# Another order for the first token group of an encoder block, and another last normalisation

### What does this kernel compute?

```python
xn = rms_norm(h, norm1_g)
z = jnp.einsum('bsd,de->bse', xn, w_in)          # 1024 -> 2048
z_a = z[..., :2 * A_WIDTH]                       # u and v, 512 each
z_b = z[..., 2 * A_WIDTH:]                       # a and g, 512 each
y_a = gmlp_spatial_gating(z_a, gmlp_ln_g, gmlp_ln_b, gmlp_w_s, gmlp_b_s)   # u * (W_s LN(gelu v) + b) per 128 tokens
y_b = conformer_conv_module(z_b, conv_w, conv_b, conv_ln_g, conv_ln_b)     # GLU, causal conv of 31 taps, LN, swish
y = jnp.concatenate([y_a, y_b], axis=-1)
h = h + jnp.einsum('bse,ed->bsd', y, w_out)
h = h + swiglu(rms_norm(h, norm2_g), w_gate, w_up, w_down)                  # hidden 2816
return rms_norm(h, final_norm_g)
```

### Which lines change?

In the first group the GLU products come ahead of the products of v: the first GLU pair is computed in two halves of 256 tokens (after two transposed tiles and after four), the second pair follows, then v, then pairs three and four with the halo between. 26 products of the identity with itself, written to a PSUM bank whose contents nobody reads, stand before and between the first three transposes. w_in is laid out and loaded in that order, in pieces of one GLU pair, and the first of them is issued once the second x tile has landed. ScalarE squares a tile ahead of evacuating an earlier one, and takes the copy of the spatial bias later. The spatial weights are loaded, masked and cast, and the convolution's weights built, earlier in the program of their engines. The queue that loads the next four x tiles issues two h stores first and waits for the third GLU pair's weights. ScalarE squares the last two of those x tiles after the first gelu of u. At the end the last tile's factor is a square root on ScalarE and a reciprocal on VectorE instead of a power on GpSimd, and VectorE makes both halves.

```diff
+            sp.dma_start(out=wstf[:], in_=wst_d.rearrange("p (h i) -> p h i", h=4)).then_inc(s["d_wst"], 16)
+            store_h(0, 0)
+            store_h(0, 1)
+            sp.wait_ge(s["d_wb2"], 16)
             sp.wait_ge(s["a_sq1"], 4)
             for k in range(4):
                 load_x(4 + k)
-            store_h(0, 0)
-            store_h(0, 1)
+            store_h(0, 2)
             sp.wait_ge(s["v_gluh"], 1)
             sp.dma_start(out=h_d[:, 0:HALO].rearrange("(k c) t -> c k t", c=128),
                          in_=hsth.rearrange("p (k t) -> p k t", k=4)).then_inc(s["d_hsth"], 16)
-            store_h(0, 2)
             transpose_tile(tile_of(4))
             store_h(0, 3)
...
-            def load_win(q, lo, hi, done):
-                lo, hi = 4096 * q + lo, 4096 * q + hi
+            def load_win(lo, hi, done):
                 gp.dma_start(out=win_f[:, lo:hi], in_=win_d[:, lo:hi]).then_inc(s[done], 16)
 
             gp.memset(half, -0.5).then_inc(s["g_half"], 1)
             gp.wait_ge(s["g_half"], 1)
-            gp.wait_ge(s["d_x0"], 16)
-            load_win(0, 0, 2048, "d_wv0")
             x_rsqrt(0)
-            load_win(0, 2048, 4096, "d_wv1")
+            gp.wait_ge(s["d_x1"], 16)
+            load_win(0, 2048, "d_wb0")
             x_rsqrt(1)
-            load_win(1, 0, 4096, "d_wb0")
+            load_win(2048, 4096, "d_wb1")
             x_rsqrt(2)
-            load_win(2, 0, 4096, "d_wb1")
+            load_win(8192, 10240, "d_wv0")
             x_rsqrt(3)
-            load_win(3, 0, 4096, "d_wu")
+            load_win(10240, 12288, "d_wv1")
             x_rsqrt(4)
+            load_win(4096, 6144, "d_wb2")
+            load_win(6144, 8192, "d_wb3")
+            load_win(12288, 16384, "d_wu")
...
+            def z_b_first(hf):
+
+                pe.wait_ge(s["d_wb0"], 16)
+                bg, ba = ZB_BANKS[0]
+                pe.wait_ge(s["a_T"], 2 * hf + 2)
+                for b, c0 in ((bg, 128), (ba, 0)):
+                    if hf == 0:
+                        wait_bank(b)
+                    for dc in range(8):
+                        ins = pe.matmul(bank(b)[:, 256 * hf:256 * hf + 256], lhsT=win_b[:, 0, dc, c0:c0 + 128],
+                                        rhs=xsT[0][:, dc, 256 * hf:256 * hf + 256], start=(dc == 0), stop=(dc == 7))
+                    if hf == 1:
+                        ins.then_inc(s["p_zb"], 1)
+                        held[b] = (s["v_glu"], 1)
...
+            def keep_warm(n):
+
+                for _ in range(n):
+                    pe.matmul(bank(7), lhsT=identb, rhs=identb.unsqueeze(1).broadcast_to([128, 4, 128]), start=True, stop=True)
...
+            keep_warm(5)
             transposes(0, 0)
+
+            pe.wait_ge(s["d_bs"], 16)
+            pe.matmul(bank(6), lhsT=ones[0:1, :], rhs=bsrow[0:1, :], start=True, stop=True).then_inc(s["p_bs"], 1)
+            held[6] = (s["a_bs"], 1)
+            keep_warm(9)
             transposes(1, 1)
-            z_v_half(0, 0)
+            keep_warm(8)
             transposes(2, 0)
-            z_v_half(1, 0)
+            keep_warm(4)
+            z_b_first(0)
             transposes(3, 1)
-            z_v_half(2, 0)
-            z_v_half(0, 1)
-            z_v_half(1, 1)
+            z_b_first(1)
+            z_b(0, 1)
             transposes(HALO_N, 0, HALO)
-            z_v_half(3, 0)
-            z_v_half(2, 1)
-            z_v_half(3, 1)
+            for hf in range(2):
+                for j in range(4):
+                    z_v_half(j, hf)
+            z_b(0, 2)
+            z_halo()
+            z_b(0, 3)
+
+            pe.wait_ge(s["v_ones"], 1)
+            pe.wait_ge(s["v_wst"], 2)
+            wait_bank(7)
...
             x_square(0)
-            act.wait_ge(s["p_bs"], 1)
-            act.copy(out=bsb, in_=bank(6).rearrange("p (h i) -> p h i", h=4)).then_inc(s["a_bs"], 1)
             x_square(1)
             evacuate(0, 0)
             x_square(2)
+            x_square(3)
             evacuate(1, 1)
-            x_square(3)
             evacuate(2, 0)
+            evacuate(3, 1)
             act.wait_ge(s["d_xh"], 16)
             square(xh[0:HALO, :], HALO, ss1[0:HALO, HALO_N:HALO_N + 1], "a_sq1", HALO_N + 1)
-            evacuate(3, 1)
+            act.wait_ge(s["p_bs"], 1)
+            act.copy(out=bsb, in_=bank(6).rearrange("p (h i) -> p h i", h=4)).then_inc(s["a_bs"], 1)
+            tanh(glu_of(0, 0), ZB_BANKS[0][0])
+            tanh(glu_of(0, 1), ZB_BANKS[1][0])
             evacuate(HALO_N, 0, HALO)
...
-                    for k in range(4):
-                        if k == 2:
-                            act.wait_ge(s["p_zh"], 1)
-                            act.activation(out=sigh, in_=bank(6, 128), func=AF.Tanh, scale=0.5).then_inc(s["a_thh"], 1)
-                        tanh(glu_of(0, k), ZB_BANKS[k][0])
-                        if k >= 2:
-                            x_square(2 * k)
-                            x_square(2 * k + 1)
+                    tanh(glu_of(0, 2), ZB_BANKS[2][0])
+                    act.wait_ge(s["p_zh"], 1)
+                    act.activation(out=sigh, in_=bank(6, 128), func=AF.Tanh, scale=0.5).then_inc(s["a_thh"], 1)
+                    tanh(glu_of(0, 3), ZB_BANKS[3][0])
+                    x_square(4)
+                    x_square(5)
...
+                    if i == 0 and h == 0:
+                        x_square(6)
+                        x_square(7)
...
+                if j == 2:
+                    act.wait_ge(s["a_sq3"], 1)
+                    act.activation(out=std, in_=ss3[:, 0:1], func=AF.Sqrt, scale=1.0).then_inc(s["a_std"], 1)
                 y_square(NT - 4 + j)
-            act.wait_ge(s["v_og"], 1)
-            act.wait_ge(s["g_r3"], NT)
-            act.activation(out=ot[3][:, 512:1024], in_=ot[3][:, 512:1024], func=AF.Identity,
-                           scale=r3[:, NT - 1:NT]).then_inc(s["a_oh"], 1)
-            act.wait_ge(s["a_oh"], 1)
+            act.wait_ge(s["a_lh"], 1)
+            act.wait_ge(s["v_eps"], 1)
+            act.wait_ge(s["a_std"], 1)
+            act.activation(out=std, in_=ss3h, func=AF.Sqrt, scale=1.0, bias=ss3e).then_inc(s["a_std"], 1)
+            act.wait_ge(s["v_out"], NT + 1)
             act.dma_start(out=y_v[:, NT - 1, 512:1024], in_=ot[3][:, 512:1024]).then_inc(s["d_yh"], 16)
...
             def output_last():
-
                 t = NT - 1
-                dve.wait_ge(s["d_y3"], 16 * (t // 4))
+                dve.wait_ge(s["a_sq3"], NT)
+                dve.tensor_scalar(out=ss3e, in0=ss3[:, t:t + 1], scalar1=RMS_EPS, scalar2=1.0, op0=ALU.add,
+                                  op1=ALU.mult).then_inc(s["v_eps"], 1)
+                output(NT - 2)
+                dve.wait_ge(s["a_std"], 2)
+                dve.reciprocal(out=r3[:, t:t + 1], in_=std).then_inc(s["v_r3"], 1)
+                dve.wait_ge(s["v_r3"], 1)
                 dve.wait_ge(s["v_lh"], 1)
                 dve.wait_ge(s["v_acc"], FINAL + NT)
-                for hf in (1, 0):
-                    dve.tensor_tensor(out=ot[3][:, 512 * hf:512 * hf + 512], in0=xres[:, t, 512 * hf:512 * hf + 512],
-                                      in1=g3row[:, 512 * hf:512 * hf + 512], op=ALU.mult).then_inc(s["v_og"], 1)
-                output(NT - 2)
-                dve.wait_ge(s["g_r3"], NT)
-                dve.wait_ge(s["v_og"], 2)
-                dve.tensor_scalar(out=ot[3][:, 0:512], in0=ot[3][:, 0:512], scalar1=r3[:, t:t + 1], scalar2=1.0,
-                                  op0=ALU.mult, op1=ALU.mult).then_inc(s["v_out"], 1)
+                dve.wait_ge(s["d_y3"], 16 * (t // 4))
+                for lo in (0, 512):
+                    dve.scalar_tensor_tensor(out=ot[3][:, lo:lo + 512], in0=xres[:, t, lo:lo + 512], scalar=r3[:, t:t + 1],
+                                             in1=g3row[:, lo:lo + 512], op0=ALU.mult, op1=ALU.mult).then_inc(s["v_out"], 1)
...
             xs_tile(0)
-            xs_tile(1)
             dve.tensor_copy(out=grow[:], in_=bank(4, 1024)).then_inc(s["v_grow"], 1)
             dve.wait_ge(s["v_grow"], 1)
+            xs_tile(1)
             xs_tile(2)
             xs_tile(3)
+
+            id_b = cpk[:, C_ID32:C_ID32 + 32].unsqueeze(1).broadcast_to([128, 16 * QUADS, 32])
+            cw_b = cpk[:, C_CWQ:C_CWQ + 16 * QUADS].unsqueeze(2).broadcast_to([128, 16 * QUADS, 32])
+            dve.scalar_tensor_tensor(out=cw[:], in0=cw_b, scalar=0.5, in1=id_b, op0=ALU.mult, op1=ALU.mult).then_inc(
+                s["v_cw"], 1)
             dve.wait_ge(s["g_r1"], HALO_N + 1)
             scale_xs(HALO_N, xh[0:HALO, :], r1[0:HALO, HALO_N:HALO_N + 1], HALO)
+            glu(glu_of(0, 0), ZB_BANKS[0][1])
+            glu(glu_of(0, 1), ZB_BANKS[1][1])
+            dve.wait_ge(s["d_wst"], 16)
+            dve.memset(wstf[64:128, :, 0:64], 0.0).then_inc(s["v_wst"], 1)
+            dve.wait_ge(s["v_wst"], 1)
+            dve.tensor_copy(out=wsT[:], in_=wstf).then_inc(s["v_wst"], 1)
             for i in range(NG):
```

(91 more changed lines are left out.)

14 lines of the change are left out of this document (3 added, 11 removed).

### What did one profiled run look like?

How to read it: one execution, slowest core, us unless ns; L and a number is a source line. 1 busy time by engine, 2 the same in 40 slices (tenths; PEclk the granted TensorE clock), 3 DMA queues, 4 the chain that set the end, 5 groups by cost and what they waited for, 6 DMA issues and landing times.

```text
span 709.9 us, 11019 instructions; the slowest of 8 cores (702.9 to 709.9 us)
## 1 busy us (share of the span) xinstructions
PE 681.6 (96%) x3632; PEld 317.5 (45%) x3696; DVE 308.5 (43%) x371; ACT 183.3 (26%) x301; POOL 96.2 (14%) x216
## 2 busy tenths in 40 slices
PE   4998999999999999999999999999999999999995
PEld 1543544543544544444444444444444444444442
DVE  2477266265464254523323233233333333356535
ACT  4442553553353341111111111111111111123213
POOL 2322233233202310100100000100010000011102
PEclk9999999999999999999999999999999999999998
DMA  8988994397179754391640000730016300022212
GB/s 193 180 209 148 139 230 78 81 164 120 47 126 151 102 82 84 85 160 37 92 87 0 1 1 0 119 60 1 0 18 103 60 0 1 1 90 90 118 60 118
DMA packets 52184, 61.00 MB, mean 86 GB/s; under 512 B 32002, under 2 KB 42370, under 8 KB 51108
## 3 DMA queue, kind: packets, MB, share of 16 engines
q1 hardware_dynamic: 46340, 36.45, 22.7%
q0 software_dynamic: 5648, 23.60, 21.1%
q10 hardware_dynamic: 144, 0.26, 0.1%
HBM read 66.03 MB, written 10.52 MB: 108 GB/s over the span
## 4 chain that ended last, share of the span: by engine, by line
PE 77%; DMA 14%; issue 2%; SPq 2%; DVE 2%; ACT 1%; POOL 1%; POOLq 0%; DVEq 0%; ACTq 0%
PE psall L591 43%; PE psall L604 19%; DMA h_scratch<-arena 4%; PE psall L573 4%; PE psall L529 4%; DMA arena<-arena 4%; PE psall L471 2%; PE psall L619 2%; DMA arena<-w_in 2%; DMA arena<-x 2%; DMA arena<-h_scratch 2%; SPq L253 1%; PE psall L544 1%; PE psall L516 1%; DMA arena<-bsb 1%
## 5 line engine op out<-in xcount | busy, mean ns | idle before, releaser
L591 PE MATMUL psall<-arena 128*128 128x512 bf16 x1379 | 314.3, 379 | 2.6 <-DMA arena<-w_up 0.7
L591 PEld LDWEIGHTS psall<-arena 128*128 128x128 bf16 x1408 | 137.5, 98 | 167.2 <-issue 2.0
L604 PE MATMUL psall<-arena 128*128 128x512 bf16 x627 | 148.5, 379 | 0.7
L983 DVE TENSOR_TENSOR arena<-arena,psall 128x512 bf16<-128x512 f32 x88 | 60.5, 688 | 191.5 <-PE psall L591 183.6
L812 ACT ACTIVATE arena<-psall 128x512 f32<-128x512 f32 x88 | 52.2, 595 | 315.9 <-PE psall L591 315.9
L989 DVE TENSOR_TENSOR arena<-arena,psall 128x1024 f32<-128x1024 f32 x72 | 88.0, 1222 | 84.1 <-PE psall L604 84.1
L604 PEld LDWEIGHTS psall<-arena 128*128 128x128 bf16 x640 | 62.5, 98 | 75.8 <-issue 0.5
L729 ACT ACTIVATE arena<-arena 128x1024 bf16<-128x1024 f32 (+2 forms) x50 | 52.0, 1040 | 104.1 <-DVE arena L975 43.6
L332 POOL TENSOR_SCALAR arena<-arena 128x1 f32<-128x1 f32 (+1 forms) x80 | 23.8, 298 | 274.4 <-ACT arena L729 206.5
L471 PE MATMUL psall<-arena 128*128 128x512 bf16 x248 | 56.1, 379 | 0.4
L573 PE MATMUL psall<-arena 128*128 128x512 bf16 x251 | 55.6, 379 | 0.3
(11 more groups left out here) (72 smaller groups left out, 316.5 us busy)
## 6 DMA issues: line engine op xcount, KB each, us to landing
arena<-h_scratch SPq DMA_DIRECT2D x32, 270.0 KB, 8.3
arena<-x SPq DMA_DIRECT2D x16, 512.0 KB, 10.2
y<-arena SPq DMA_DIRECT2D x15, 512.0 KB, 2.6
arena<-w_gate POOLq DMA_DIRECT2D x9, 512.0 KB, 8.5
arena<-w_up POOLq DMA_DIRECT2D x9, 512.0 KB, 12.6
arena<-w_in POOLq DMA_DIRECT2D x3, 1024.0 KB, 18.5
arena<-w_down POOLq DMA_DIRECT2D x3, 1024.0 KB, 8.8
arena<-w_down POOLq DMA_DIRECT2D x2, 1280.0 KB, 19.6
```

Of the source, the lines that this page charges most:

```text
L591: ins = pe.matmul(bank(bk), lhsT=wt[:, 1024 * c + 128 * dc:1024 * c + 128 * dc + 128], rhs=hnT[g][:, dc, :], start=(dc == 0), stop=(dc == 7))
L604: ins = pe.matmul(bank(bk + hf), lhsT=actT[ui % 2][:, c, 128 * j:128 * j + 128], rhs=wdb[p % 2][:, 1024 * c + 512 * hf:1024 * c + 512 * hf ...
L983: dve.tensor_tensor(out=actT[ui % 2][:, c, :], in0=sl[m % 2], in1=bank(PU_BANKS[m % 2]), op=ALU.mult).then_inc(s["v_act"], 1)
```

### How long did it take before?

| what | value |
|---|---|
| median of 3 runs | 710.26 us (710.01 to 713.25) |
| profiled execution: its own time | 711.45 us |
| its span, slowest core (core 0) | 709.9 us |
| spans of the other cores | 702.9 to 708.9 us |
| TensorE busy | 681.6 us (96%) |
| VectorE, ScalarE, GpSimd busy | 308.5, 183.3, 96.2 us |
| granted TensorE clock, mean, core 0 | 0.994 of full speed |

### Faster or slower?

The edit hardly moved the run time (+0.30%).

The changed kernel takes 712.4 us (median of 20 runs) against 710.4 us: ratio 1.0030 with a 95% interval of 1.0020 to 1.0039, slower by about 2 us. The forecast was 708.0 us in a range up to 711.8. In a few executions of either kernel one die runs at a lower clock and takes far longer; the ratios and intervals leave these out.

The account below looks back on a forecast made before the run. TensorE was taken to bound nearly the whole span, with only waits and slow-clock stretches at its ends to win. Gains of 0.8 + 0.5 + 1 = 2.3 us took 710.26 to 708.0 us, range 703.5 to 711.8 us.

Parts of the forecast that it names:

- likeliest case: Whole kernel: time within 0.5% of the old one, chance 0.48; faster by over 0.5% had 0.36, slower 0.16.
- The end, 1 us: Last normalisation: two one-column steps and two half-wide products finish at 705.6 instead of 706.59, a gain of 1 us.
- The start, 0.8 us: First group: first useful product at about 19 us instead of 17.02, group shorter by some 2.8 us, leaving about 0.8 us.
- The convolution, 0.5 us sooner: First convolution: new load order and spatial and convolution weights out of the way let it start sooner, 0.5 us taken.
- The slow stretch of 5.32 us: First convolution's second half: took 5.32 us at a lower clock, after waiting 2.39 us for the h_scratch loads.
- The way to the slower side: First convolution: x lands 3.4 us later, the convolution waits that much longer; with the tail's 1 us gained, 712.7 us.

### Why was the prediction wrong?

The prediction summed three gains: 0.8 us at the start of the first group, 0.5 us at the first convolution and 1 us at the end, from 710.3 to 708.0 us. The kernel became 2 us slower, 712.4 us. Its likeliest case, a time within 0.5% of the old one, did come, but not the gain.

**The main cause** of the loss is that three loads of weights go out late, and 1.6 us hang on it. The weights of the third and fourth GLU pair and of u are issued by GpSimd only after the reciprocal root of the halo tile (the 32 tokens ahead of the core's own). In the new order that root waits for the halo's square on ScalarE, the square for the copies of the third and fourth tile, and the last of these for TensorE's fourth transposes, which now stand behind the unread products and the first GLU products. So the weights went out at 22 to 26 us, and on core 3 the DMA engines were busy only 57% of the time from 24 to 28 us. On six of the eight cores x and the loads of h_scratch (the GLU results that come back for the convolution) follow from there: these loads start 12.0 to 13.5 us after the group's first product with the spatial weights, against 9.1 to 10.8 us before. With the three weight loads alone moved ahead of the root, the ratio to the kernel before fell from 1.0030 to 1.0007: 1.6 of the 3.1 us that the change loses beside its tail.

**The end, 1 us: the size right, half of it by luck.** With the new last normalisation alone on the kernel before the time was 709.4 us, 0.14% or 1.0 us less. But the path from the last sum to the last store's issue got shorter by only 0.5 us (4.60 to 4.13): from the read of the last square to the end of the second half the prediction had 2.0 us, and it took 2.5 (704.68 to 707.15), with 0.6 us of handovers where 0.3 were left for them. The rest lies behind the issue, for which the prediction had no term: from the issue of the last store to the end of the span it was 3.0 to 3.2 us on the eight cores before and 2.3 to 2.5 us after. Why is not known.

**The start, 0.8 us: mis-sized.** The prediction put the first useful product at 19 us, kept on the fast clock by the 26 unread products, and let the group shorten by 2.8 us. The first product came between 16.6 and 20.8 us, 19.0 on average, and at the fast clock. But from it to the first spatial product it took 25.5 us on every core (20.81 to 46.29 on core 3) where it had taken 27.0 on average (17.02 to 44.24 on core 0), so the group shortened by 1.5 us only: each core waits 1.25 us between the two halves of the first GLU pair for the copy of the fourth transposed tile, and the prediction had put that wait at nothing. On average the spatial products start 0.3 us later than before (44.5 against 44.2 us), and up to 1.6 us later on the same core, and the metric is the slowest core. The 26 unread products have no measurable part in the result: taking them out left the ratio at 1.0031. Without them the first product came at 16.8 to 18.3 us on all cores, but the sixteen products of the first half took 3.57 us on most of them instead of 1.91.

**The convolution, 0.5 us sooner: the step that failed.** The prediction counted pieces of weights (five instead of four ahead of x) and took their issue as given; it did not ask which instruction stands in front of each load in GpSimd's order. The first loads of h_scratch started 2.5 us later on average (56.9 against 54.4 us), not sooner. The slow stretch of 5.32 us that it hoped to shorten stood on one core of eight in that execution; the others took 3.64 us before as well. The way to the slower side that the prediction named, x landing later with 712.7 us, had the place and the size, though the range, up to 711.8 us, left it out. It did not have the reason: with x asked for after four pieces again, and nothing else changed, the time was 713.1 us, because two stores stood in front of the request and the weights were still late. The Trainium skill's page "DMA: Bandwidth & Descriptors", section "Issuing engines are not separate DMA queues", says that transfers started by different engines end on the same 16 DMA engines and interleave. The trace agrees: asked for at 31.02 instead of 33.07 us on core 0, with the late weights still on their way, x took 16.78 us to land instead of 13.98.

**A second, smaller cause.** In the changed kernel two of the four x tiles are squared behind the tanh of the fourth GLU pair and two behind the first gelu of u, and three are scaled a step later, so that two tiles in a row follow the second gate. SyncE's queue issues the loads of h_scratch only behind the transpose of the last scaled tile. With weights and x both requested early, the loads still started 11.1 us after the first spatial product on every core, and the ratio was 1.0008, no better than with the early weights alone. With the squares and scalings put back where they were it was 9.6 to 10.5 us and the ratio fell to 0.9998, 0.7 us, with overlapping intervals. The prediction had seen no cost in that move. The last 0.9 us between that kernel and the new tail alone are not explained: in the two profiled executions the loads of h_scratch start at almost the same time (54.9 and 54.7 us on average), and the other parts of the change, such as the earlier spatial and convolution weights, were not run alone.

### What carries over to other kernels?

Before a reorder is priced, ask of every load which instruction of its issuing engine stands in front of it, and what that one waits for: a load with no data dependence can still hang on a chain through three engines, as here through TensorE, ScalarE and GpSimd. A low DMA share in a stretch whose loads end the next waits shows it. Issuing earlier the loads that left the DMA engines idle gained 1.6 us here; asking earlier for the load behind them, on its own, gained nothing. When products are put in to hold a clock up, count what they cost on the cores where the clock has not risen yet, because the slowest core sets the time.

### What did the runs show of the hardware?

- The same nine unread products, 512 columns each, took 2.12 us on three cores of one execution (236 ns each, the 2.4 GHz level) and 3.88 to 4.02 us on the other five (about 440 ns each, the 1.2 GHz level), while the granted clock of the profile's rows reads 1.00 in all these stretches. Ahead of them all eight had run the same five products, transposes and bias products. The start does not decide it: cores 1, 2 and 6 began at 6.28 to 6.36 us, as core 5 did (6.32), and were slow; cores 4 and 7 began at 7.81 and 7.71 us and were fast. The Trainium skill's page "TensorE: Matmul & The Clock Gate", section "Part 1: The HAM clock gate (the "warmup" mystery)", says that the number of products at the low clock differs from run to run of the same kernel; here it differs between cores of one run.
- The square root's table load took 1.28 us on ScalarE, in the shadow of TensorE's last products, and the squares after it needed no second load. The Trainium skill's page "ScalarE: Activation LUTs", section "What ACT_TABLE_LOAD costs", has the same 1283 ns and adds about 1380 ns of drain for each switch. No row of this trace shows such a drain, and the measured rows decide here: the instruction before ended at 698.73 us, the load started at 698.74 and the first root at 700.04.
